# A trunk of two layers on eight cores: another order in the pooling opening and in the first seven-product group

## The edit

In the opening, pool_scale is loaded as one row, and TensorE spreads it over the partitions with a row of ones (two matmuls between two batches of 8 warm-up matmuls, where there was one batch of 16); the 128-partition broadcast load goes. The load of x's first block and its square come in two halves. The edges of the band come in three loads on another queue. The pooled columns lie shifted by 8 in PSUM, so that a block's band is one matmul except in block 0; before, block 3 needed two as well. The copy to `pooled` becomes a shifted copy and, for each pair, a small copy of the wrapped columns. The bias is loaded between the two halves of pool_w and added to x in h_f, not in place, so that it doesn't wait for the band products.

In the first seven-product group one operand is turned after each half of A11, A12 and S2 (before: one, one, two, two and none), `turn_act(0, ...)` moves into S1 and S3, the lists of ScalarE and VectorE are ordered anew, and GpSimd's third sum of that group waits until VectorE has split A12's weights.

```diff
-WARM = 16
+WARM = 8
...
-            for t in range(NT):
+            sp.dma_start(x[:, 0, half(0)], x_in_d[0][:, half(0)]).then_inc(x_half_in, 16)
+            sp.dma_start(x[:, 0, half(1)], x_in_d[0][:, half(1)]).then_inc(x_in[0], 16)
+            for t in range(1, NT):
                 sp.dma_start(x[:, t, :], x_in_d[t]).then_inc(x_in[t], 16)
-            sp.dma_start(scale_b[:, :], pool_scale.unsqueeze(0).broadcast_to([P, D])).then_inc(scale_in, 16)
+                if t < NT - 1:
+                    rest = slice(1, 2) if t == 1 else slice(2, NT)
+                    sp.dma_start(edge[:, rest, :, :, :], edge_d[:, rest]).then_inc(edge_in[t], 16)
...
-            sp.dma_start(bias_b[:, :], pool_b.unsqueeze(0).broadcast_to([P, D])).then_inc(bias_in, 16)
+                if i == 0:
+                    sp.dma_start(bias_b[:, :], pool_b.unsqueeze(0).broadcast_to([P, D])).then_inc(bias_in, 16)
...
+            pe.wait_ge(ones_made, 1)
+            pe.wait_ge(scale_in, 16)
+            for h in range(2):
+                pe.matmul(bank[:, 6 + h, :], ones_row[:, :], scale_row[:, half(h)], start=True, stop=True
+                          ).then_inc(scale_spread, 1)
+            for _ in range(WARM):
+                pe.matmul(bank[:, 0, :], junk[:, 0:P], junk[:, :], start=True, stop=True)
...
-                    lo, hi = (REACH if t == 0 else 0), (BAND - REACH if t == NT - 1 else BAND)
-                    col = t * P - REACH
-                    ins = pe.matmul(bank[:, c, col + lo:col + hi], rows, win[:, lo:hi], start=t == 0,
+                    lo = 2 * REACH if t == 0 else 0
+                    col = t * P - 2 * REACH
+                    ins = pe.matmul(bank[:, c, col + lo:col + BAND], rows, win[:, lo:BAND], start=t == 0,
                                     stop=t == NT - 1, skip_group_check=True)
                     if t == 0:
-                        ins = pe.matmul(bank[:, c, T - REACH:T], rows, win[:, 0:REACH], start=False, stop=False,
-                                        skip_group_check=True)
+                        pe.matmul(bank[:, c, T - 2 * REACH:T], rows, win[:, 0:lo], start=False, stop=False,
+                                  skip_group_check=True)
                     elif t == NT - 1:
-                        pe.matmul(bank[:, c, 0:REACH], rows, win[:, BAND - REACH:BAND], start=False, stop=True,
-                                  skip_group_check=True).then_inc(banded, 1)
+                        ins.then_inc(banded, 1)
...
-                        elif i < 3:
-                            gate_up(g, q, (((10,), (11,)), ((12, 13), (14, 15)), ((), ()))[i])
-                            if q == S2:
-                                turn_act(0, False)
+                        elif q in (A11, A12, S2):
+                            for j in range(2):
+                                gate_up(g, q, (j,))
+                                turn_op(10 + 2 * ORDER.index(q) + j)
+                        elif q in (S1, S3):
+                            gate_up(g, q, (0,))
+                            turn_act(0, q == S3)
+                            gate_up(g, q, (1,))
...
             for c in range(KC):
                 act.wait_ge(banded, c + 1)
-                nc.scalar.activation(pooled[:, c, :], bank[:, c, :], ACT.Copy).then_inc(pooled_act, 1)
+                nc.scalar.activation(pooled[:, c, REACH:T], bank[:, c, 0:T - REACH], ACT.Copy).then_inc(pooled_act, 1)
+                if c % 2 == 1:
+                    nc.scalar.activation(pooled[:, c - 1:c + 1, 0:REACH], bank[:, c - 1:c + 1, T - REACH:T], ACT.Copy
+                                         ).then_inc(pooled_ends, 1)
...
-                nc.vector.tensor_tensor(x[:, t, :], x[:, t, :], bias_b[:, :], ALU.add).then_inc(x_biased, 1)
+                dve.wait_ge(root_done, t + 1)
+                nc.vector.tensor_tensor(h_f[:, t, :], x[:, t, :], bias_b[:, :], ALU.add).then_inc(x_biased, 1)
...
             dve.wait_ge(bias_scaled, 1)
             biased(0)
-            biased(1)
...
             mixed(0)
-            biased(2)
+            biased(1)
             dve.wait_ge(gain_in, 16)
             first_norm(0)
             mixed(1)
-            split_lo(0)
+            biased(2)
             first_norm(1)
+            mixed(2)
             operand_lo(0)
             biased(3)
-            mixed(2)
+            split_lo(0)
             mixed(3)
             operand_lo(1)
+            split_lo(1)
...
-            first_sum(1)
-            operand_lo(8)
             split_lo(3)
             bottom_product(0)
+            operand_lo(8)
+            second_sum_first_group()
             bottom_product(1)
             operand_lo(9)
             operand_lo(10)
-            second_sum_first_group()
+            split_lo(4)
             operand_lo(11)
-            split_lo(4)
+            split_lo(5)
...
                 landed(pool, load_gu(g, 3))
+                if g == 1:
+                    pool.wait_ge(t2_done, 1)
+                    is_split(pool, gu(1, A12))
                 pool.wait_ge(t1_done, g)
                 nc.gpsimd.tensor_tensor(out=raw[1][:, 0:n], in0=raw[3][:, 0:n], in1=raw[1][:, 0:n], op=ALU.subtract
```

More of the change, by code:

```diff
@@ L209, in build @@
         h_f = at("h_f", [P, NT, D], F32, o_act + 16 * K)
+        scale_row, ones_row = at("scale_row", [1, D], F32, o_act), at("ones_row", [1, P], F32, o_act + 4 * K)
         s_f = [at(f"s_f{j}", [P, 4, T], F32, o_act + 8 * K * j) for j in range(2)]
@@ L281, in build @@
         ms2_b = stats(128, 1)
+        ss_half, ms_half = stats(137, 1), stats(138, 1)
         first_root, attn_root, first_exp, first_silu = stats(133, 1), stats(134, 1), stats(135, 1), stats(136, 1)
@@ L287, in sem @@
             return ctx.enter_context(nc.semaphore(name))
-        x_in, edge_in = [sem(f"x_in{t}") for t in range(NT)], sem("edge_in")
-        gain_c_in, scale_in, bias_in = sem("gain_c_in"), sem("scale_in"), sem("bias_in")
+        x_in, edge_in = [sem(f"x_in{t}") for t in range(NT)], [sem(f"edge_in{t}") for t in range(NT - 1)]
+        gain_c_in, scale_in, bias_in, x_half_in = sem("gain_c_in"), sem("scale_in"), sem("bias_in"), sem("x_half_in")
         pool_w_in = [sem(f"pool_w_in{i}") for i in range(2)]
@@ L295, in build @@
         inner_filled, inner_made, junk_made = sem("inner_filled"), sem("inner_made"), sem("junk_made")
-        bias_scaled, block_banded, x_biased = sem("bias_scaled"), sem("block_banded"), sem("x_biased")
+        bias_scaled, x_biased = sem("bias_scaled"), sem("x_biased")
+        ones_made, scale_spread, scale_copied, half_mean = (sem("ones_made"), sem("scale_spread"), sem("scale_copied"),
+                                                            sem("half_mean"))
         set_loaded = sem("set_loaded")
@@ L300, in build @@
         pool_w_scaled, banded = sem("pool_w_scaled"), sem("banded")
-        pooled_act = sem("pooled_act")
+        pooled_act, pooled_ends = sem("pooled_act"), sem("pooled_ends")
         y_done, x_mixed, h_done = sem("y_done"), sem("x_mixed"), sem("h_done")
@@ L598, in _ @@
                 for c in range(KC):
+                    if t == 0 and c == 6:
+                        pe.wait_ge(scale_copied, 1)
                     rows = x[:, t, blk(c)]
                     win = band[:, t, c // 2, :]
-                    lo, hi = (REACH if t == 0 else 0), (BAND - REACH if t == NT - 1 else BAND)
-                    col = t * P - REACH
-                    ins = pe.matmul(bank[:, c, col + lo:col + hi], rows, win[:, lo:hi], start=t == 0,
+                    lo = 2 * REACH if t == 0 else 0
+                    col = t * P - 2 * REACH
+                    ins = pe.matmul(bank[:, c, col + lo:col + BAND], rows, win[:, lo:BAND], start=t == 0,
                                     stop=t == NT - 1, skip_group_check=True)
                     if t == 0:
-                        ins = pe.matmul(bank[:, c, T - REACH:T], rows, win[:, 0:REACH], start=False, stop=False,
-                                        skip_group_check=True)
+                        pe.matmul(bank[:, c, T - 2 * REACH:T], rows, win[:, 0:lo], start=False, stop=False,
+                                  skip_group_check=True)
                     elif t == NT - 1:
-                        pe.matmul(bank[:, c, 0:REACH], rows, win[:, BAND - REACH:BAND], start=False, stop=True,
-                                  skip_group_check=True).then_inc(banded, 1)
-                if t < NT - 1:
-                    ins.then_inc(block_banded, 1)
+                        ins.then_inc(banded, 1)
             def pool_out(t):
@@ L619, in pool_out @@
                             pe.wait_ge(pooled_act, 2 * g + c + 1)
+                            pe.wait_ge(pooled_ends, g + 1)
                             pe.wait_ge(pool_w_scaled, 2 * g + c + 1)
@@ L662, in plain_step, with gate_up @@
                          for k in range(4)], u, (op_lo_done, n)).then_inc(gu_done, 1)
-            def gate_up(g, q, turns=((), ())):
```

(103 more changed lines are left out.)

## The computation

```python
def trunk(x, ...):                          # x: (1, 512, 1024) f32, twice with the same weights
    h = rms_norm(x, norm_mix[0])            # layer 0
    pooled = windowed_mean(h, w) - h        # w = 2, 4, 8, 16: one window per 256 columns
    x = x + (pooled @ pool_w[g] + pool_b[g]) * pool_scale
    x = x + (silu(h2 @ gate) * (h2 @ up)) @ down      # h2 = rms_norm(x), 1024 -> 2816 -> 1024
    ...                                     # layer 1: attention, then a second SwiGLU
    return x
```

## The kernel as it stood

| what | before |
|---|---|
| time, median of 3 runs | 562.94 us |
| profiled execution: time; span of its slowest core | 560.17 us; 558.6 us |
| TensorE matmul busy | 543.9 us, 97% of the span |
| VectorE, ScalarE, GpSimd busy | 406.0, 276.3, 84.0 us |
| TensorE's share of the chain that ended last | 86% |
| DMA: bytes, mean rate | 87.41 MB, 156 GB/s |
| mean granted TensorE clock, 8 cores | 0.993 to 1.000 |

### Profiler output for the unedited kernel

One profiled execution on the slowest core, in us unless ns is written; L12 is line 12 of the kernel. 1 busy time (PEld: TensorE's weight loads), 2 busy tenths in 40 slices (PEclk: granted clock), 3 DMA queues, 4 the chain that ended last, 5 costly groups with the idle time before them and its releaser, 6 DMA issues.

```text
span 558.6 us, 7897 instructions; the slowest of 8 cores (556.0 to 558.6 us)
## 1 busy us (share of the span) xinstructions
PE 543.9 (97%) x2658; PEld 452.8 (81%) x2658; DVE 406.0 (73%) x399; ACT 276.3 (49%) x323; POOL 84.0 (15%) x45
## 2 busy tenths in 40 slices
PE   6999979999999999999999999999999999999997
PEld 4977868888888788888888788888988887888886
DVE  1697966583577997563368996672799878998985
ACT  3456354151432732431341741563667669778772
POOL 3003302004231530006032430000302100000000
PEclk9999989999999999999999999999999999999999
DMA  8972004543036029340045035453555799999971
GB/s 194 261 279 76 1 0 112 190 118 110 1 100 202 2 87 287 85 143 1 1 127 176 1 109 197 147 189 70 176 182 170 246 321 326 308 312 327 338 250 39
DMA packets 41926, 87.41 MB, mean 156 GB/s; under 512 B 1696, under 2 KB 7072, under 8 KB 41888
## 3 DMA queue, kind: packets, MB, share of 16 engines
q1 hardware_dynamic: 41600, 86.64, 49.7%
q10 hardware_dynamic: 288, 0.27, 0.2%
HBM read 86.38 MB, written 0.52 MB: 156 GB/s over the span
## 4 chain that ended last, share of the span: by engine, by line
PE 86%; DVE 5%; ACT 3%; issue 3%; DMA 2%; SPq 0%; DVEq 0%; ACTq 0%
PE bank L580 50%; PE bank L572 25%; PE bank L586 4%; PE bank L565 4%; PE bank L622 2%; DMA x<-x 2%; ACT w_hi L977 1%; DVE w_lo L1344 1%; PE bank L603 1%; ACT act_hi L1075 0%; PE bank L831 0%; ACT pt_hi L1218 0%; DVE stat L1644 0%; DVE k_s L427 0%; DVE pt_lo L1348 0%
## 5 line engine op out<-in xcount | busy, mean ns | idle before, releaser
L1344 DVE TENSOR_TENSOR w_lo<-raw,w_hi 128x2048 fp32r<-128x2048 f32 (+1 forms) x57 | 142.7, 2513 | 41.2 <-ACT w_hi L977 41.0
L977 ACT ACTIVATE w_hi<-raw 128x2048 fp32r<-128x2048 f32 (+1 forms) x58 | 109.0, 1889 | 87.3 <-PE bank L580 84.2
L572 PE MATMUL bank<-w_hi,op_hi 128*128 128x512 f32 x312 | 86.3, 399 | 0.0
L580 PE MATMUL bank<-w_lo,op_hi 128*128 128x512 f32 x312 | 83.7, 390 | 0.8 <-DVE w_lo L1344 0.8
L580 PE MATMUL bank<-w_hi,op_lo 128*128 128x512 f32 x312 | 84.3, 392 | 0.0
L580 PEld LDWEIGHTS bank<-w_lo,op_hi 128*128 128x128 f32 x312 | 58.5, 188 | 13.7 <-issue 1.2
L580 PEld LDWEIGHTS bank<-w_hi,op_lo 128*128 128x128 f32 x312 | 59.0, 190 | 12.8 <-issue 0.2
L572 PEld LDWEIGHTS bank<-w_hi,op_hi 128*128 128x128 f32 x312 | 57.7, 190 | 11.0
L572 PE MATMUL bank<-w_hi,act_hi 128*128 128x512 f32 x176 | 48.6, 394 | 0.0
L580 PE MATMUL bank<-w_lo,act_hi 128*128 128x512 f32 x176 | 47.8, 389 | 0.0
L580 PE MATMUL bank<-w_hi,act_lo 128*128 128x512 f32 x176 | 47.8, 389 | 0.0
(11 more groups left out here) (204 smaller groups left out, 821.8 us busy)
## 6 DMA issues: line engine op xcount, KB each, us to landing
raw<-w_gu SPq DMA_DIRECT2D x28, 1024.0 KB, 8.4
raw<-w_down SPq DMA_DIRECT2D x14, 1024.0 KB, 10.6
in_op<-w_gu SPq DMA_DIRECT2D x12, 1024.0 KB, 14.3
raw<-w_qkv SPq DMA_DIRECT2D x6, 1024.0 KB, 6.0
in_op<-w_down SPq DMA_DIRECT2D x6, 1024.0 KB, 20.4
raw<-w_o SPq DMA_DIRECT2D x4, 1024.0 KB, 5.2
x<-x SPq DMA_DIRECT2D x4, 512.0 KB, 9.6
raw<-w_gu SPq DMA_DIRECT2D x4, 512.0 KB, 15.2
```

What stands on the lines that cost most here:

```text
L572: pe.matmul(out, a[0], w[0], start=bool(start), stop=False, skip_group_check=True)
L580: ins = pe.matmul(out, a[i], w[j], start=False, stop=bool(last and stop), skip_group_check=True)
L977: nc.scalar.activation(split_tile(u)[0][:, 0:n], source(u)[:, 0:n], ACT.Copy).then_inc(hi_done, 1)
L1344: nc.vector.tensor_tensor(lo[:, 0:n], source(u)[:, 0:n], hi[:, 0:n].bitcast(F32), ALU.subtract).then_inc(lo_done, 1)
```

## Expected

TensorE, busy 97% of the span, was taken as the bound, with gains only from its idle or low-clock stretches in the first 105 us. 1.5 + 0.5 + 4.3 = 6.3 us; 562.9 - 6.3 = 556.6 us, range 553.8 to 560.5.

## Measured

Run time went down by 0.68%.

The changed kernel took 559.5 us (median of 5 runs, 559.06 to 559.72); the kernel before, beside it, took 564.05 us (median of 5). The ratio is 0.9932 with a 95% interval of 0.9919 to 0.9944: faster by 0.7%, some 3.8 us. Run once more on another occasion it gave 0.995 (0.9932 to 0.9968), some 2.8 us. The ratios leave out executions in which one die ran at a lower clock than the other, while the medians in us hold them, and that of 564.05 us holds two (575.84 and 635.35 us), so a gain in us is taken from the ratio.

What follows compares the result with a forecast made beforehand.

Steps and rivals of the forecast that it cites:

- The wait in the first group: First seven-product group: 3.06 us wait for an operand's low part plus 1.7 us of lower clock, together 4.8, counted 4.3 us.
- The opening: Kernel start, TensorE waiting for x: lighter loads and fewer matmuls end the band products 2 to 3 us sooner; counted 1.5 us.
- The feared late half of pool_w: Opening: pool_w's second half, arrived at 21.10 us, now behind the bias; third window's products need it; could stop TensorE 2 us.
- The wait for a weight's low part: TensorE's 0.82 us wait at 46.85 us for the second weight's low part should mostly go; counted 0.5 us.
- The rival: 565 us: pool_w stops TensorE 2 us; GpSimd's delayed sum stretches S2 and S1 splits 3.7 us each; no separate chance given.

## Looking back

### Why the prediction was right in its direction and too high in its gain

Forecast were 6.3 us of gain, to 556.6 us, with a range of 553.8 to 560.5 us; measured were 559.5 us, 0.9932 of the kernel before, a gain of some 3.8 us, and 0.995 or some 2.8 us (560.44 us) when it was run once more. The main cause of the gain is the one that was named: in the first seven-product group TensorE no longer stands 3.06 us before a turn, and no longer works at the lower of its two levels (1.2 of 2.4 GHz) behind it. The new order of that group alone, put into the kernel before, gave 0.9956 of its time (some 2.5 us); the new opening alone gave 0.9987, which can't be told from nothing.

- **The wait in the first group, counted at 4.3 us.** The mechanism was right. The turn's idle time went from 3.06 us to none, the split on VectorE from 5.99 to 2.29 us, and the granted clock of the stretch from 70 to 80 us from 0.88 to 1.00. The size was too large, 4.3 us against some 2.5 us with this part alone: VectorE's list was only put in another order, and a new wait for an operand's low part stands some 15 us earlier, 1.1 to 1.6 us with this part alone and 0.6 us in the whole change. On a core where the clock had not fallen behind the old wait (three of the eight in the trace before), only 3.06 us less the new wait were to be had.
- **The opening, counted at 1.5 us.** The band products were to end 2 to 3 us sooner, and the term was sized on one core, as if all eight began alike. On the slowest core after, the products with pool_w began at 22.82 us, against 21.65 us on the profiled core before. There TensorE went through the two matmuls that spread pool_scale and the second batch of warm-up matmuls at the lower level (3.78 and 3.59 us, on the fastest core 1.98 and 1.90 us), and the band, ready at 7.69 us, waited for it until 12.47 us. With 16 warm-up matmuls in place of 8 ahead of the spread and the 8 behind it kept, no core did so, and the cores' spans lay within 2.0 us of each other (555.3 to 557.3 us). So much of the opening's gain is on the cores that don't set the time. The feared late half of pool_w stopped TensorE too, for 2.4 us on core 7, but that core was ahead; with the opening alone it stopped the slowest core, for 2.8 us.
- **The wait for a weight's low part, counted as 0.5 us of gain.** It did not go, it moved: before, 0.82 us stood before the third plain step; after, 1.25 us before the first, since the first weights' low part now comes behind more of VectorE's work.
- **What was left out: the odd groups.** The prediction took everything behind the first group as unchanged. But the same diff moved the turns of the second half behind A12 in groups 3 and 5 as well. There 2.6 us of new waits took the place of 1.3 us, and the way from the first product with down weights to the end grew from 443.7 to 445.5 us. With that order alone put back, the kernel took 557.78 us (0.9917), and the way was 443.7 us again. By the times alone the two kernels can't be told apart; by this way they can, on all eight cores. This step was put at nothing and cost 1.8 us on every core; between the forecast gain and the measured one lie some 2.5 us.
- **The rival, 565 us by new waits at pool_w and slower splits.** It did not come about. The longest split of the first group beside one of GpSimd's sums took 3.24 us, not 6, and no wait of TensorE followed it.

The losses before, too, were read from a mild execution. The profiled slowest core before ended after 558.6 us at a mean clock of 0.997, but in 28 other executions of that kernel the slowest core had a median span of 561.2 us and a clock of 0.985 to 0.994, mostly 0.985 to 0.988. In those executions cores at 0.987 took 561.1 us on average and cores at 1.000 took 555.2 us, so some 6 us go with such a clock. The slowest core after had 0.999 or more in the first 5 runs, though this mean does not count the slow start, where the granted clock reads 1.00. The clock falls in two places, in the opening and behind the wait of the first group. In the trace before, cores 4 and 6 fell only in the opening (0.61 to 0.70 from 10 to 20 us), cores 0 to 3 and 5 only behind the wait (0.83 to 0.88 from 70 to 80 us), and core 7 in neither place; that the slowest core of the other executions met both is an inference from its lower mean. Each part of the change takes one place away: with the first group's part alone the slowest core stayed at 0.990 or 0.991, with the opening alone at 0.991 to 0.997. That fits with the parts giving less one by one (0.44% and 0.13%) than the whole change with the odd groups put back (0.83%). Which core of a single run met which fall is known only where there is a trace of it, so the sum of the parts is argued here, not shown run by run.

The prediction had no term for the clock in the opening. Before, the fall there put the start of the products with pool_w to 24.5 and 24.3 us on cores 4 and 6; after, the slow start put it to 22.6 and 22.8 us on cores 3 and 6. Neither was foreseen: that the latest start came 1.7 us sooner, close to the 1.5 us counted for the opening, is luck.

Left open is what of the first group's gain is due to holding back GpSimd, and what to the order of the lists: they were changed together in every run.

### What to carry to other kernels

Read a diff for what it changes outside the place it is about: one condition on the parity of the group cost 1.8 us in two groups that nobody looked at. Where the time is that of the slowest of eight cores, lay the cores' timelines side by side before pricing a gain; a saving on the cores that are early is worth nothing, and a kernel's own start can put cores microseconds apart. When an engine's list is full, moving work in it moves waits: look for the wait that takes the old one's place.

### What the runs showed of the hardware that was not expected

TensorE began at the lower level on every core: the first 8 warm-up matmuls took 3.19 to 3.57 us in the four traces with a batch of 8, and 8 of them at the upper level 1.90 us. The granted clock read 1.00 in those first stretches, so there only the lengths of the matmuls tell the level. With 16 of them in one batch (the kernel before, the first group alone, and both kernels with a longer first batch) the batch took 4.89 to 6.56 us on every core: the step up came within it. With 8, and the spread behind them (two matmuls with a single row of weights), the spread took 3.8 us on 15 of 32 cores in four traces and the next 8 matmuls 3.59 us as well, so that the level stayed low through 10.8 us of matmuls without a gap.

The spread also stood right ahead of a fall: with one batch of 16 and the spread at the upper level, core 6 had no gap of TensorE's work up to the band, and yet the clock went to 0.50 from about 11 us on. With 8 more warm-up matmuls between the spread and the band, no core of the one trace fell in that stretch.

The same wait did not have the same effect on every core. In the kernel before, TensorE waited 3.1 us for the operand's low part in the first group on all eight cores; the granted clock behind it fell on five (0.83 to 0.88 from 70 to 80 us) and stayed at 1.00 on three. In the opening it waited 2.4 us for the band on core 3 and kept 1.00 up to 20 us, and 1.5 us on core 6, where the clock was 0.61 and then 0.70. So the fall that a trace shows behind a wait on one core need not be there on the next.
